# Two plain first chunks per up phase, and the cache roll spread over both layers of a decoder trunk

## The chip, the cores and the metric

The kernel runs on one core of a Trainium2 chip. The metric is the device time of one execution, in microseconds, given as the median of several runs. Engines: PE (TensorE, with its weight loads as PEld), DVE (VectorE), ACT (ScalarE), POOL (GpSimd), SP (SyncE, which issues most DMAs). Each engine works through its own instructions in order and waits at semaphores.

## What is computed

One step of a two-layer decoder trunk, for a prompt of 1024 tokens and 8 samples of 4 tokens, 1056 tokens in all. Each layer is a mixer (dilated attention and retention in the first, latent attention in the second), an output projection and a gated MLP with a convolution over tokens. The MLP, and one output that only moves data, are what matters here:

```
u = h @ w_up                       # h: 1056 x 1024 after RMSNorm, w_up: 1024 x 5632
gate, up = u[..., :2816], u[..., 2816:]
conv = 3-tap causal convolution of gate over tokens, per column
y = (silu(conv) * up) @ w_down     # 2816 x 1024
new_a_k_s, new_a_v_s = the old caches, shifted by 4 tokens   # (8, 2048, 8, 64) each
```

## The kernel before

**Tokens and chunks.** The 1056 tokens are three tiles of 352. The 2816 gate columns and the 2816 up columns are cut into 22 chunks of 128, numbered (g, s): groups g = 0 to 10, s = 0 or 1. The up phase of a layer goes through the chunks in this order. Every product is done in three passes, on a rounded part (hi) and a rest (lo) of each operand, so that float32 accuracy is kept: ACT makes hi by a copy, DVE makes lo by a subtraction (`make_hi` L854, `make_lo` L859).

**Plain and sum form.** A plain chunk (`up_tile`, L1075) is two parts (gate, up) x three tiles x 8 blocks of the inner dimension x 3 passes, 144 matmuls. In the sum form (`up`, L1102), the products of the first two token tiles with gate and up are formed from seven half-depth products (BANK_1 to BANK_7), in the manner of Strassen, and the third tile is done plainly: 11 steps of 12 matmuls. For it POOL forms four sums of weights per chunk (SUM_1 to SUM_4, in five operations, `form`, L867), and once per layer sums and differences of tokens ("turns", TURN_1 to TURN_4, L1345 to L1361 on POOL and L1518 on DVE). DVE puts the products together (`half`, L1457: L1471), scales them into the window (L1486, L1497, L1415), convolves (L1427, L1430, L1437), and after ACT's silu (L1243) scales and multiplies (L1442, L1452, L1453).

**Order on the engines.** The instructions of each engine are written out by hand for each chunk. While PE works on one chunk, ACT, DVE and POOL make the operands of the next one; an operand is overwritten after its last step on PE (`LAST_USE`, L762). The raw gate weights have one buffer for all chunks, the raw up weights two. SP loads the gate weights of the chunk after next (`load_gate`, L837, issued at L842) when four low parts of the next chunk are done and its five sums formed (`wait_gate_used`, L1019). In `half`, DVE takes its steps in order; the low part of the next chunk's GATE_1 stands between the first two additions (L1481), those of SUM_1, SUM_3 and UP_1 behind the convolution (L1499), and behind them the seventh addition (L1504), for which PE waits ahead of its fifth step (`combined(1, 7)`, L1143).

**The first chunks.** Chunk (0,0) is plain (`first_up`, L1085): gate tile and up tile in turn, into banks 0 to 2 and 3 to 5. Its tokens are split as the norm's tiles come (L519 on ACT, L525 on DVE). Behind the first gate tile stands the last sum of squares of the norm (`sums.sum(pe, 2, 6)`, L489 and L491), for which DVE adds the last projection tile (L655) and ACT squares it (L474). Chunk (0,1) is in the sum form already, with an order of its own (`ORDER_FIRST`, `first_half` L1522): POOL forms turns and sums for it from the moment the second projection tile has been added (L1343), and TURN_3 behind the plain chunk's last product (L1353 to L1361). PE waits ahead of (0,1)'s fifth step for all products of chunk (0,0) to be multiplied (L1145).

**The roll.** POOL issues the shifted copies of the caches from DRAM to DRAM, 4088 KB each, 8 for keys and 8 for values (`roll`, L3755, DMA at L3759). Before, all 16 lie in the first layer's up phase, one ahead of the sums of every chunk from (1,1) to (9,0), and POOL waits for each to land before it forms SUM_3 of that chunk:

```
with pool.Fori(0, DEC_BATCH) as i:
    roll.roll(pool, i, 0)
    refill(i + 1, 0, i + 1, 1, lambda: roll.wait_rolled(pool, i, 0))
    roll.roll(pool, i, 1)
    refill(i + 1, 1, i + 2, 0, lambda: roll.wait_rolled(pool, i, 1))
```

Of the kernel before, what the change touches and what calls it, by code (L numbers as in the profile page):

```python
# [39 lines left out]
KC = D_MODEL // P  # L40
# [713 lines left out]
class Mlp:  # L754
# [4 lines left out]
    ORDER_FIRST = (SUM_2, SUM_4, SUM_1, SUM_3, GATE_1, GATE_2, UP_1, UP_2)  # L759
# [55 lines left out]
    def round_of(self, g, s):  # L815

        return g * 2 + (self.call * (FC - 1) + s - 1)
# [102 lines left out]
    def __call__(self, layer, w_out, mix, gain, project, norm, restored, begun, roll=None, ahead=None, final=None):  # L920
# [73 lines left out]
        def groups(eng, body, looped=None):  # L994

            body(0, True, False)
            with eng.Fori(0, GROUPS - 2) as i:
                body(i + 1, False, False)
            body(LAST_GROUP, False, True)

        with nc.Block() as block:

            @block.sync
            def _(sp):
                def next_up(g, s, first):

                    if first:
                        sp.wait_ge(self.first_split, START + call + 1)
                        self.wait_up(sp, g, 1)
                    else:  # L1010
                        sp.wait_ge(self.w_split, START + (self.round_of(g, s) + 1) * 8)
                        sp.wait_ge(self.formed, START + (self.round_of(g, s) + 1) * 5)
                        if s == 0:
                            self.wait_up(sp, g, 1)
                        else:
                            self.wait_up(sp, g + 1, 0)
                    self.load_up(sp, g + 1, s)

                def wait_gate_used(g, s, first):  # L1019
                    sp.wait_ge(self.w_split, START + self.round_of(g, s) * 8 + (6 if first else 4))  # L1020
                    sp.wait_ge(self.formed, START + (self.round_of(g, s) + 1) * 5)
# [7 lines left out]
                def body(g, first, last):  # L1029
                    if first:  # L1030
                        sp.wait_ge(self.first_split, START + call + 1)
                        self.load_gate(sp, 0, 1)
                    if not last:
                        next_up(g, 0, first)
                    if not first:
                        keep(g - 1, 1)
                    if not last:
                        self.load_gate(sp, g + 1, 0, lambda: wait_gate_used(g, 1, first))
                        next_up(g, 1, False)
                        keep(g, 0)  # L1040
                        self.load_gate(sp, g + 1, 1, lambda: wait_gate_used(g + 1, 0, False))
# [7 lines left out]
                groups(sp, body)  # L1049

                wait_gate_used(LAST_GROUP, 1, False)
# [22 lines left out]
            def _(pe):  # L1074
                def up_tile(part, n):  # L1075
                    for k in range(KC):
                        if part == 0:
                            split.wait_split(pe, n, k)
                        for w, x in SPLIT:
                            mm = nc.tensor.matmul(c.bank[TILES * part + n][:, 0:TILE], operands[:, 2 * part + k // HALF, w, k % HALF, :],  # L1080
# [4 lines left out]
                def first_up():  # L1085
                    pe.wait_ge(self.first_split, START + call + 1)
                    for n in range(TILES):
                        up_tile(0, n)
# [3 lines left out]
                        up_tile(1, n)  # L1092
# [9 lines left out]
                def up(g, s, second):  # L1102
# [27 lines left out]
                    if not second:  # L1130
                        pe.wait_ge(self.copied, START + self.round_of(g, s))
# [12 lines left out]
                    if second:  # L1144
                        multiplied()  # L1145
# [3 lines left out]
                    turned_of(2)  # L1149
                    products(self.BANK_5, self.SUM_1, turns(self.TURN_1), True, True)  # L1150
# [31 lines left out]
                def body(g, first, last):  # L1182
                    if first:
                        first_up()
# [2655 lines left out]
```

## Time and profile before

| | |
|---|---|
| median of 3 runs | 3058.94 us (3054.68 to 3059.58) |
| the profiled execution | 3060.31 us, its span 3058.4 us |
| PE busy | 2842.8 us (93%) |
| DVE busy | 1863.8 us (61%) |
| ACT busy | 1053.0 us (34%) |
| POOL busy | 677.6 us (22%) |
| first layer's up phase, first matmul to the first of the down phase | 748.04 to 1300.85 us, 552.8 us |
| second layer's | 2285.21 to 2777.66 us, 492.5 us |

Times of the trace are microseconds from the start of the span. PE's row counts the time in which any matmul runs, at whatever clock the throttle grants (1.00 in the tables is the full 2.4 GHz). A share of the whole span says little here, since the two up phases differ by 60 us: the rows below are taken from single stretches.

### The profile page before, as it was taken

The numbers are of one execution on the slowest core, as the hardware profiler recorded it, in microseconds if no ns is written. First come the engines' busy times: TensorE is split into PE (matmuls) and PEld (weight loads), VectorE is DVE, ScalarE is ACT, GpSimd is POOL, SyncE is SP. The second block draws the span as 40 slices with busy tenths as digits, with TensorE's granted clock in tenths as the row PEclk, the third lists the DMA queues.
The fourth block names the chain that finished last, engine by engine and source line by source line (L and its number), as shares of the span: only waits on it lengthen the run. The fifth ranks groups of instructions, "written<-read, shape, count | busy, mean of one in ns | idle before, by whom it ended". The sixth has DMA issues, their size and how long they took to land. (4 is left out here: it accounts for less than half of the span.)

```text
span 3058.4 us, 52884 instructions
## 1 busy us (share of the span) xinstructions
PE 2842.8 (93%) x20722; PEld 2604.6 (85%) x20722; DVE 1863.8 (61%) x3319; ACT 1053.0 (34%) x1847; POOL 677.6 (22%) x482
## 2 busy tenths in 40 slices
PE   8999999888899888999989999988897999999998
PEld 7888899778888888999988666655797999999998
DVE  3445444545877777765553444468449888886555
ACT  4444311333322222245543333322223323334544
POOL 3101222004322223200121000034043333340001
PEclk9999999999999999999999999999898999999999
DMA  6121111751377775277742000157311222226776
GB/s 195 54 67 52 33 51 46 290 221 49 105 237 246 236 237 178 97 245 224 226 141 69 15 15 1 53 212 304 112 56 42 70 80 80 69 70 195 223 220 209
DMA packets 280684, 406.79 MB, mean 133 GB/s; under 512 B 21914, under 2 KB 218548, under 8 KB 272884
## 3 DMA queue, kind: packets, MB, share of 16 engines
q1 hardware_dynamic: 272056, 295.32, 30.2%
q0 software_dynamic: 8448, 108.93, 9.9%
q8 instruction: 131, 2.15, 0.3%
q14 instruction: 49, 0.40, 0.0%
HBM read 357.66 MB, written 112.19 MB: 154 GB/s over the span
## 5 line engine op out<-in xcount | busy, mean ns | idle before, releaser
L1098 PE MATMUL psum<-mlp_halves,mlp_operands 128*128 128x352 f32 x4032 | 685.1, 327 | 66.5 <-DVE mlp_combine L1471 39.5
L1098 PEld LDWEIGHTS psum<-mlp_halves,mlp_operands 128*128 128x128 f32 x4032 | 661.4, 192 | 74.0 <-DVE mlp_combine L1471 44.1
L1175 PE MATMUL psum<-mlp_ring 128*128 128x352 f32 x3168 | 517.9, 324 | 7.0 <-issue 4.4
L1175 PEld LDWEIGHTS psum<-mlp_ring 128*128 128x128 f32 x3168 | 511.0, 188 | 9.5 <-issue 7.4
L918 DVE TENSOR_TENSOR mlp_ring<-mlp_ring_whole,mlp_ring 128x864 fp32r<-128x864 f32 x264 | 286.0, 1090 | 207.0 <-ACT mlp_ring L912 205.5
L1866 PE MATMUL psum<-h_ab,w_in_halves 128*128 128x352 f32 x2016 | 340.5, 326 | 3.3 <-PEq L281 2.3
L1866 PEld LDWEIGHTS psum<-h_ab,w_in_halves 128*128 128x128 f32 x2016 | 321.8, 189 | 17.1 <-issue 10.9
L912 ACT CAST mlp_ring<-mlp_ring_whole 128x864 fp32r<-128x864 f32 x264 | 241.1, 915 | 274.1 <-DMA mlp_ring_whole<-products_spill 274.0
L1098 PE MATMUL psum<-mlp_turns,mlp_operands 128*128 128x352 f32 x1512 | 260.9, 321 | 0.0
L1098 PEld LDWEIGHTS psum<-mlp_turns,mlp_operands 128*128 128x128 f32 x1512 | 243.9, 188 | 0.0
L607 PE MATMUL psum<-mlp_halves,project_w 128*128 128x352 f32 x1152 | 188.9, 326 | 8.3 <-DVE project_w L635 8.3
L607 PEld LDWEIGHTS psum<-mlp_halves,project_w 128*128 128x128 f32 x1152 | 187.6, 191 | 9.0 <-DVE project_w L635 8.6
L857 ACT CAST mlp_operands<-mlp_operands_whole 128x512 fp32r<-128x512 f32 x168 | 103.5, 621 | 218.7 <-POOL mlp_operands_whole L877 70.2
L483 POOL TENSOR_TENSOR norm_temps<-norm_temps 128x352 f32<-128x352 f32 x54 | 67.1, 1261 | 481.0 <-ACT norm_temps L474 480.4
L857 ACT CAST mlp_operands<-mlp_raw 128x512 fp32r<-128x512 f32 x124 | 76.3, 617 | 247.1 <-PE psum L1098 148.1
L865 DVE TENSOR_TENSOR mlp_operands<-mlp_operands_whole,mlp_operands 128x512 fp32r<-128x512 f32 x168 | 130.5, 799 | 34.1 <-POOL mlp_operands_whole L880 34.1
L865 DVE TENSOR_TENSOR mlp_operands<-mlp_raw,mlp_operands 128x512 fp32r<-128x512 f32 x124 | 111.4, 900 | 50.5 <-ACT mlp_operands L857 50.4
L2165 POOL TENSOR_TENSOR w_in_halves<-w_in_raw,w_in_halves 128x1024 fp32r<-128x1024 f32 x27 | 64.2, 2378 | 310.4 <-ACT w_in_halves L2034 310.4
L1471 DVE TENSOR_TENSOR mlp_combine<-mlp_combine,psum 128x352 f32<-128x352 f32 x210 | 108.5, 517 | 39.6 <-PE psum L1098 37.6
L1243 ACT ACTIVATE conv<-conv 128x1072 f32<-128x1072 f32 x44 | 48.4, 1100 | 201.5 <-DVE conv L1437 201.5
L3565 PE MATMUL psum<-xT,ls_qT 32*32 32x256 f32 x1920 | 85.4, 417 | 18.0 <-DVE xT L3687 8.6
L3213 ACT ACTIVATE xT<-xT,mla_neg_max 128x128 f32<-128x128 f32 (+7 forms) x64 | 49.2, 769 | 149.5 <-DVE mla_neg_max L3303 149.5
(369 smaller groups left out, 4224.8 us busy)
## 6 DMA issues: line engine op xcount, KB each, us to landing
mlp_ring_whole<-in_w_down SPq DMA_DIRECT2D x264, 256.0 KB, 2.8
mlp_ring_whole<-products_spill SPq DMA_DIRECT2D x264, 176.0 KB, 3.6
mlp_raw<-in_w_up SPq DMA_DIRECT2D x66, 512.0 KB, 4.1
out_new_a_k_s<-in_cache_a_k POOLq DMA_DIRECT2D x8, 4088.0 KB, 15.1
out_new_a_v_s<-in_cache_a_v POOLq DMA_DIRECT2D x8, 4088.0 KB, 15.2
products_spill<-window SPq DMA_DIRECT2D x44, 528.0 KB, 4.0
w_in_raw<-in_w_in_ab SPq DMA_DIRECT2D x28, 512.0 KB, 4.5
mlp_raw_up<-in_w_up SPq DMA_DIRECT2D x22, 512.0 KB, 3.9
```

The lines of the kernel that those rows point to most:

```text
L483: self.c.nc.gpsimd.tensor_tensor(self.gather_to[:, n, :], self.gather_to[:, n, :], self.slot(o, n), ALU.add).then_inc(norm.gathered, 1)
L607: mm = nc.tensor.matmul(c.bank[self.bank_of(o, n)][:, 0:TILE], self.weights[o % 2][:, wx, k, :], self.halves[:, x, k, tokens_of(n)], start ...
L857: self.c.nc.scalar.copy(self.hi(operand), source).then_inc(self.w_hi, 1)
L865: self.c.nc.vector.tensor_tensor(self.lo(operand), source, self.hi(operand).bitcast(F32), ALU.subtract).then_inc(self.w_split, 1)
L912: self.c.nc.scalar.copy(slot[:, 0], self.ring_whole[q % self.RING][:, 1]).then_inc(self.ring_hi, 1)
L918: self.c.nc.vector.tensor_tensor(slot[:, 1], self.ring_whole[q % self.RING][:, 1], slot[:, 0].bitcast(F32), ALU.subtract).then_inc(self.ri ...
L1098: mm = nc.tensor.matmul(c.bank[bank][:, 0:TILE], operands[:, operand, w, k, :], tokens(x, k), start=begin and k + w + x == 0, stop=end and ...
L1175: mm = nc.tensor.matmul(c.bank[bank_set(at) + o][:, 0:TILE], slot[:, w, o * P:(o + 1) * P], slot[:, x, self.WIDE:], start=k + w + x == 0, ...
L1471: tt(out, one, two, ALU.add).then_inc(self.combined, 1)
L1866: mm = nc.tensor.matmul(c.bank[tile_bank(t)][:, 0:TILE], halves[ch % 2][:, x, j, :], h[:, y, j, tokens_of(n)], start=j + x + y == 0, stop= ...
L2165: nc.gpsimd.tensor_tensor(halves[ch % 2][:, 1].rearrange("p k n -> p (k n)"), raw[:, ch % 2].rearrange("p k n -> p (k n)"), halves[ch % 2] ...
L3565: mm = nc.tensor.matmul(c.bank[i][quarter(G % QUARTERS), 0:2 * HALF], qT[quarter(i), f, b, :], keys_T[G % TURNED_RING][quarter(i), f].rear ...
```

## The change

In both layers chunk (0,1) is computed plainly too, its split weights lying in the four operand slots of the sums. The up products of the two plain chunks go to banks 3, 5 and 7. The sums of tokens TURN_1 and TURN_2 wait on POOL for the third tile's norm. The sums of weights are formed first for chunk (1,0): SUM_2 and SUM_4 behind the last plain gate tile, TURN_3 behind the first plain up tile of chunk (0,1), SUM_1 and SUM_3 behind the last one. SP, ACT and DVE get an order of their own for the two plain chunks. The rolls are issued one per group, for groups 2 to 9, ahead of the sums of the group's second chunk: keys beside the first layer's up phase, values beside the second's. `groups` now runs a first and a second group by themselves and loops over eight.

```
+    ORDER_FIRST = (GATE_1, GATE_2, UP_1, UP_2, SUM_2, SUM_4, SUM_1, SUM_3)
+    ORDER_LAST_PLAIN = (1, 0, 2)
+    PLAIN_BANKS = ((0, 1, 2), (3, 5, 7))
...
     SP
+                def first():
+                    sp.wait_ge(self.first_split, START + call * 3 + 1)
+                    self.load_gate(sp, 0, 1)
+                    self.wait_up(sp, 0, 1)
+                    self.load_up(sp, 1, 0)
+                    sp.wait_ge(self.first_split, START + call * 3 + 2)
+                    self.load_gate(sp, 1, 0)
+                    sp.wait_ge(self.first_split, START + call * 3 + 3)
+                    self.wait_up(sp, 1, 0)
+                    self.load_up(sp, 1, 1)
+                    keep(0, 0)
+                    wait_gate_used(1, 0, 2)
+                    self.load_gate(sp, 1, 1)
...
     PE
+                def first():
+                    pe.wait_ge(self.first_split, START + call * 3 + 1)
+                    for n in range(TILES):
+                        up_tile(0, 0, n)
+                        if n == 0:
+                            pe.wait_ge(norm.rooted, START + sums.call * TILES + 1)
+                            sums.sum(pe, 2, 6)
...
+                        up_tile(0, 1, n)
+                    pe.wait_ge(self.first_split, START + call * 3 + 3)
+                    pe.wait_ge(self.gate_taken, START + (chunk(0, 0) + 1) * TILES)
+                    for n in range(TILES):
+                        up_tile(1, 0, n)
+                    pe.wait_ge(self.multiplied, START + (chunk(0, 0) + 1) * (TILES + 1))
+                    for n in self.ORDER_LAST_PLAIN:
+                        up_tile(1, 1, n)
...
                     combined(1, 7)
-                    if second:
-                        multiplied()
                     products(self.BANK_2, self.GATE_2, tokens(1, 0), True, True)
                     products(self.BANK_LAST_GATE, self.GATE_2, tokens(1, 2), False, True)
                     split_of(self.SUM_1)
                     turned_of(2)
+                    if second:
+                        multiplied()
...
     ACT
+                def first():
+                    self.wait_gate(act, 0, 1)
+                    nc.scalar.copy(operands[:, 4:6, 0]..., self.raw_gate...).then_inc(self.first_hi, 1)
+                    self.wait_up(act, 0, 1)
+                    nc.scalar.copy(operands[:, 6:8, 0]..., self.raw_up[1]...).then_inc(self.first_hi, 1)
+                    silu(0, 0)
+                    self.wait_gate(act, 1, 0)
+                    self.wait_up(act, 1, 0)
+                    act.wait_ge(self.up_ready, START + call * 2 * TILES + TILES)
+                    for operand in ORDER_FIRST[0:4]:
+                        make_hi(1, 0, operand)
+                    turn_high(self.TURN_2, self.turns_formed, call * 7 + 4)
+                    turn_high(self.TURN_1, self.turns_formed, call * 7 + 2)
+                    turn_high(self.TURN_4, self.fourth_formed, call + 1)
+                    refill(0, 1, 1, 0, ORDER_FIRST[4:6])
+                    silu(0, 1)
+                    turn_high(self.TURN_3, self.turns_formed, call * 7 + 7)
+                    refill(0, 1, 1, 0, ORDER_FIRST[6:8])
...
     POOL
-                pool.wait_ge(project.added, START + (project.chunks0 + KC - 1) * TILES + 2)
+                pool.wait_ge(norm.inverted, START + (sums.call + 1) * TILES)
...
+                def first_waits(operand):
+                    if operand in (self.SUM_2, self.SUM_4):
+                        pool.wait_ge(self.gate_ready, START + (call + 1) * 2 * TILES)
+                    else:
+                        if operand == self.SUM_1:
+                            form_third()
+                        pool.wait_ge(self.up_ready, START + (call + 1) * 2 * TILES)
+
+                self.form(pool, 1, 0, first_waits)
...
+                group(1)
+                with pool.Fori(0, DEC_BATCH) as i:
+                    roll.roll(pool, i, call)
+                    refill(i + 2, 0, i + 2, 1, lambda: roll.wait_rolled(pool, i, call))
+                    refill(i + 2, 1, i + 3, 0)
                 refill(LAST_GROUP, 0, LAST_GROUP, 1)
...
     DVE
+                def plain_gates(s, before_last):
+                    for n in range(TILES - 1):
+                        dve.wait_ge(self.gate_ready, START + (call * 2 + s) * TILES + n + 1)
+                        take_gate(s, n, c.bank[self.PLAIN_BANKS[0][n]])
+                    before_last()
+                    dve.wait_ge(self.gate_ready, START + (call * 2 + s + 1) * TILES)
+                    take_last_gate(s, c.bank[self.PLAIN_BANKS[0][TILES - 1]])
...
+                def first():
+                    banks = [c.bank[b] for b in self.PLAIN_BANKS[1]]
                     old_gates(0, 0, True)
+                    plain_gates(0, split_second)
+                    convolve(0, 0, True)
+                    scale_conv(0, 0)
+                    multiply(0, 0, banks, lambda n: ...)
+                    low(*ORDER_FIRST[0:4])
                     form_fourth()
                     dve.wait_ge(self.fourth_formed, START + call + 1)
                     turn_low(self.TURN_2, 1)
                     turn_low(self.TURN_1, 2)
                     turn_low(self.TURN_4, 3)
+                    old_gates(0, 1, True)
+                    plain_gates(1, lambda: None)
+                    convolve(0, 1, True)
+                    low(self.SUM_2, self.SUM_4)
+                    scale_conv(0, 1)
+                    multiply(0, 1, banks, lambda n: ...)
                     turn_low(self.TURN_3, 4)
+                    low(self.SUM_1, self.SUM_3)
```

Here `split_second` is the two DVE subtractions that make the low parts of chunk (0,1)'s gate and up weights, and `low` makes those of chunk (1,0).

## Rows read from the trace of the kernel before

**Rows 1.** Chain that ended last: start us, length us, what; second layer's up phase

```profile
2341.21 430.04 PE psum L1098 x2688
```

**Rows 2.** Busy time by stretch: stretch and length, engines (instructions), granted clock, DMA share, GB/s

```profile
748.04:818.86 70.82, 49.32 (x282) 47.71 (x281) 66.32 (x75) 23.12 (x38) 34.34 (x17) 0.86 0.12 43
818.86:840.22 21.36, 21.15 (x134) 20.86 (x133) 11.09 (x18) 5.55 (x9) 7.65 (x6) 1.00 0.60 206
840.22:866.03 25.81, 22.94 (x132) 22.65 (x133) 19.81 (x35) 6.77 (x12) 7.61 (x6) 0.93 0.76 250
1207.23:1237.03 29.80, 24.19 (x135) 23.90 (x134) 26.48 (x45) 6.65 (x12) 8.60 (x5) 0.89 0.23 71
1237.03:1258.01 20.98, 20.98 (x134) 20.98 (x133) 17.76 (x32) 6.41 (x10) 7.94 (x5) 1.00 0.24 76
```

**Rows 3.** Waits of PE, first layer's up phase: total us, times, longest us

```profile
PE psum L1098 <- DVE mlp_combine L1471: 39.5, 16, 5.6
PE psum L1098 <- DVE window L1453: 12.4, 1, 12.4
PE psum L491 <- ACT norm_temps L474: 9.1, 1, 9.1
```

**Rows 4.** Timeline of PE, second layer's start: start us, length us, [idle before]

```profile
2341.21 6.47 PE L1098 MATMUL psum<-mlp_halves,mlp_operands 128*128 128x352 f32 x24 [12.43 <-DVE window L1453]
```

**Rows 5.** Timelines of DVE, then POOL, first layer's start

```profile
749.69 11.25 DVE L525 SCALAR_TENSOR_TENSOR mlp_halves<-xT,gains_sb,mlp_halves 128x352 fp32r<-128x352 f32 x6
...
766.15 3.95 DVE L525 SCALAR_TENSOR_TENSOR mlp_halves<-xT,gains_sb,mlp_halves 128x352 fp32r<-128x352 f32 x8
...
747.20 2.70 POOL L1347 TENSOR_TENSOR mlp_turns_whole<-mlp_turns_whole,gains_sb 128x1408 f32<-128x1408 f32 x1
```

**Rows 6.** Instructions on tile conv: ns minimum/median/maximum, first and last start us

```profile
L1427 DVE TENSOR_SCALAR conv<-window,taps_sb x44: 836/839/3732, 784.2 to 2772.8; 128x1072 f32<-128x1072 f32 x44
L1430 DVE SCALAR_TENSOR_TENSOR conv<-window,taps_sb,conv x44: 1333/1335/4191, 787.9 to 2773.7; 128x1072 f32<-128x1072 f32 x44
```

**Rows 7.** DMA issues of L842, 1208 to 1215 us: time to landing

```profile
DMA to landing us min/median/max: 3.8/3.8/3.8
```

**Rows 8.** Instructions of L1518, of L1513, of tile mlp_raw (2350 to 2750 us): ns minimum/median/maximum

```profile
L1518 DVE SCALAR_TENSOR_TENSOR mlp_turns_whole<-xT,gains_sb,mlp_turns_whole x8: 572/576/584, 773.4 to 2312.0; 128x352 f32<-128x352 f32 x8
...
L1513 DVE TENSOR_TENSOR mlp_turns<-mlp_turns_whole,mlp_turns x6: 1616/1618/1626, 775.5 to 2315.7; 128x1408 fp32r<-128x1408 f32 x6
...
L865 DVE TENSOR_TENSOR mlp_operands<-mlp_raw,mlp_operands x58: 678/684/1552, 2358.2 to 2747.1; 128x512 fp32r<-128x512 f32 x58
...
L882 POOL TENSOR_TENSOR mlp_operands_whole<-mlp_raw x10: 1292/1292/1293, 2349.7 to 2727.4; 128x512 f32<-128x512 f32 x10
```

**Rows 9.** Timeline of all engines around the first roll

```profile
814.62 0.75 POOL L3759 DMA_DIRECT2D out_new_a_k_s<-in_cache_a_k  x1
...
814.78 0.37 SPq L842 DMA_DIRECT2D mlp_raw<-in_w_up  x1
...
832.30 0.62 ACT L857 CAST mlp_operands<-mlp_raw 128x512 fp32r<-128x512 f32 x1 [10.79 <-DMA mlp_raw<-in_w_up]
...
842.07 0.39 SPq L842 DMA_DIRECT2D mlp_raw<-in_w_up  x1
...
845.62 1.33 DVE L1430 SCALAR_TENSOR_TENSOR conv<-window,taps_sb,conv 128x1072 f32<-128x1072 f32 x1 [0.17 <-DVE conv L1427]
...
851.00 5.66 PE L1098 MATMUL psum<-mlp_halves,mlp_operands 128*128 128x352 f32 x24 [2.87 <-DVE mlp_combine L1471]
```

**Rows 10.** Timeline of all engines in the chunk behind the last roll

```profile
1209.05 0.37 SPq L842 DMA_DIRECT2D mlp_raw<-in_w_up  x1
...
1212.50 1.33 DVE L1430 SCALAR_TENSOR_TENSOR conv<-window,taps_sb,conv 128x1072 f32<-128x1072 f32 x1 [0.16 <-DVE conv L1427]
...
1216.25 3.43 DVE L865 TENSOR_TENSOR mlp_operands<-mlp_operands_whole,mlp_operands 128x512 fp32r<-128x512 f32 x2
...
1220.76 3.60 PE L1098 MATMUL psum<-mlp_halves,mlp_operands 128*128 128x352 f32 x11 [5.61 <-DVE mlp_combine L1471]
```

More of the change, by code:

```diff
@@ L815, in round_of @@
     def round_of(self, g, s):
-        return g * 2 + (self.call * (FC - 1) + s - 1)
+        return g * 2 + (self.call * (FC - 2) + s - 2)
     def wait_step(self, eng, g, s, step):
@@ L918, in ring_low, with __call__ @@
         self.c.nc.vector.tensor_tensor(slot[:, 1], self.ring_whole[q % self.RING][:, 1], slot[:, 0].bitcast(F32), ALU.subtract).then_inc(self.ring_split, 1)
-    def __call__(self, layer, w_out, mix, gain, project, norm, restored, begun, roll=None, ahead=None, final=None):
+    def __call__(self, layer, w_out, mix, gain, project, norm, restored, begun, roll, ahead=None, final=None):
         c, nc, d = self.c, self.c.nc, self.c.d
@@ L992, in bank_set, with groups @@
             return 4 * (at % 2)
[L994 to L999, printed above, removed]
+        def groups(eng, first, second, body):
+            first()
+            second()
+            with eng.Fori(0, GROUPS - 3) as i:
+                body(i + 2, False)
+            body(LAST_GROUP, True)
         with nc.Block() as block:
@@ L1278, in body, with group @@
+                def group(g, second, last):
+                    copy_first(g, 0, second)
+                    refill(g, 0, g, 1, ORDER[0:7])
+                    silu(g, 0)
+                    refill(g, 0, g, 1, ORDER[7:8])
+                    copy_first(g, 1, False)
                     if not last:
@@ L1302, in _ @@
                 sums.root(act, 2, 6)
-                groups(act, body)
+                groups(act, first, lambda: group(1, True, False), lambda g, last: group(g, False, last))
                 def take_tail(r):
@@ L1576, in _ @@
                     nc.vector.memset(window[s][:, 0:2], 0.0)
-                groups(dve, body)
+                groups(dve, first, lambda: group(1, False), group)
                 for q in range(4, QS):
@@ L3802, in trunk @@
                 latent_samples(c, mix, q_lat, q_rs, c_new, krT, c_rows, latent_weights.at, project, d["w_o_c"][0], pages)
-            mlp(1, d["w_o_c"][0], mix, 3, project, norm, 2, True, ahead=final.load, final=final)
+            mlp(1, d["w_o_c"][0], mix, 3, project, norm, 2, True, roll, ahead=final.load, final=final)
 _INS = ["x_prompt", "x_sample", "cache_a_k", "cache_a_v", "state_ret", "cache_c_kv", "cache_k_rope",
```

173 lines of the change are left out of this document (61 added, 112 removed).

## The prediction

> **What bounds the kernel now.** I read the views in this order: PE's waits over the first layer's up phase, the same stretch of the second layer as a timeline, each wait's neighbourhood on DVE and POOL, and busy time by stretch. In the up phase TensorE is the bound wherever nothing makes it wait: in the second layer it runs 2688 products in one piece of 430.04 us, 0.160 us each [rows 1]. A chunk in the sum form is 11 steps of 12 products, and an undisturbed one takes 20.98 us [rows 2]. The losses stand in two places. At the **start** PE waits 9.1 us for ACT's last square (L474) and 12.4 us for DVE's last product (L1453) [rows 3], in the second layer 12.43 us for L1453 again [rows 4]. Beside the **rolls** it waits 39.5 us in 16 pieces for DVE's L1471 [rows 3], which only the first layer has.
>
> Behind the 9.1 us is DVE slowed by POOL: six L525 take 11.25 us while POOL forms turned tokens, eight take 3.95 us when it is still [rows 5]. Behind the 12.4 us is the same thing: the convolution's L1427 and L1430 take 3.73 and 4.19 us at worst, 0.84 and 1.34 at the median [rows 6]. DVE operations with both inputs in SBUF, and the L1427 kind, take turns with POOL's, one for one; those that read PSUM do not slow.
>
> **The change part by part.** All clock times below are the first layer's; the second layer's start has the same gaps.
>
> *Start, removed.* POOL's turns move behind the third norm, so the splits of the second tile run at 0.5 us: the 9.1 us go, and only about 0.1 is left. The order on PE becomes 288 plain products (46.1 us) and two pairs for the sums (about 1): the first sum-form chunk (1,0) is due 47 us after the first gate tile, at 795. Before, it began at 70.82 us [rows 2], after 276 products. The 12 more products (1.9 us) are in that figure.
>
> *Start, added.* PE waits for the first chunk's gates to be taken and its products to be multiplied before it reuses banks. POOL's four turn operations (2.7 us each alone [rows 5]) now lie beside the splits of the second chunk's weights and the first convolution; taking turns, I get the multiply done some 35 us after the first gate tile, 1 us before PE asks. I cost this at nothing; the cover is the three gate tiles of the second chunk. On SP, the loads of gate (1,0) and up (1,1) now stand behind the second split, and the load of gate (1,1) behind the spill of chunk (0,0) and all five sums; each of these loads is 3.8 us [rows 7] and its user, POOL or ACT, is later still in this schedule. ACT's two copies of the second chunk's weights stand ahead of its silu, while PE does the first chunk.
>
> What is late next: the sums for (1,0) may only be formed after the second chunk's three gate tiles, 36 us after the first gate tile (784), because they overwrite its weights; DVE has the low parts, the fourth turn, three turn splits and the second convolution to do in just that stretch, and SUM_2's low part stands behind the convolution. DVE's own work from there to SUM_2: three low parts of 0.7, four L1518 of 0.57, three L1513 of 1.62, L1427, L1430 and L1437, of L1430's form (3.5 together), small copies 0.5, SUM_2 0.7: some 14 us [rows 6, 8]. POOL's in the same time: five sums of 1.3 [rows 8] and three third-turn operations, of L1347's shape and a little over its 2.7 [rows 5], 15 us. One for one they add: 29 us, to 813. PE wants SUM_2 at 797.5, after the first step. It waits 15 to 16 us in all, part of it before the first step for the taken gate. With 2 us of lower clock behind it (PE busy in the row of the start in [rows 2] is 49.3 us for 277 products of 0.160, 5 us over, behind two stalls) the start costs 47 + 15.5 + 2 = 64.5 instead of 70.8. I take **6 us gained per layer, 12 in all**. The bounds: all of the wait hidden gives 23 per layer; POOL and DVE colliding in one more turn operation and the low clock lasting gives 0.
>
> *Rolls, removed.* From 818.86 to 1237.03 stand 17 chunks that take 418.2 us; 17 of 20.98 are 356.7 [rows 2]. The 16 rolls in a row thus cost 61.5 us, 3.8 each. **-61.5.**
>
> *Rolls, added.* Eight per layer, one to every second chunk, sixteen as before. Here lies the choice: not 3.8 each, since in a row of rolls each lateness is carried on and paid once, while a lone roll pays going in and coming out. Both are in the trace. Going in: the first roll is issued at 814.62, the gate load at 814.78, and ACT gets the data at 832.30, 17.5 us later [rows 9] where 3.8 is usual [rows 7]. DVE, in order, stands before the low part of GATE_1; the chunk of the roll itself loses only 0.4 us (21.36), the next one loses 4.8 (25.81) [rows 2]. In that next chunk the following load is issued 1.85 us after its start and L1430 runs at +5.4 [rows 9]. Coming out: after the last roll, the chunk from 1207.23 has its load at +1.82 and L1430 at +5.27 [rows 10], the same state to 0.15 us, but no roll beside the load. So it lands in 3.8 us, POOL starts its sums at once, and they take turns with DVE's convolution: L865 twice in 3.43 us, and PE waits 5.61 us instead of 2.87 [rows 9, 10]. That chunk takes 29.80, with a granted clock of 0.89 where an undisturbed one has 1.00, and the one behind it 20.98 [rows 2]. A lone roll is then 21.36 + 29.80 - 2 x 20.98 = 9.2 us. How long the lower clock lasts behind such a stall varies (busy PE 22.94 and 24.19 in the two disturbed chunks [rows 2]), so I take 0.6 off: 8.6. **16 x 8.6 = +138.** The bounds: 21.36 + 25.81 - 41.96 = 5.2 without POOL's collision, 9.2 with all of it. The second layer's rolls meet the same loop, so I price them the same. SP's loads and spills beside them are those of the first layer's loop; POOL's wait for the landing ends before it needs SUM_3, as before.
>
> *Sum*, against the profiled execution's own 3060.31 (its span is 3058.4, and 1.9 lie around it): -61.5 + 138 - 12 = +64, 3124; the median of the runs is 1.4 lower, so **3123 us**.
>
> **The rivals.**
> First, the lone roll is absorbed and the kernel is *faster*. Place: the gate load beside the roll. If it lands before ACT and DVE ask for it, no lateness starts. ACT's idle time before 832.30 is 10.79 us [rows 9], so it asked at 821.5, and the point of decision is a landing within 6.7 us of the issue; from there the loss falls to the 0.4 of the chunk itself. Time: -61.5 + 6 - 12 = -67, 2991. For it: two chunks have 7 us of slack on DVE. Against: the one lone first roll in the trace lands its load after 17.5. The Trainium skill (DMA: Bandwidth & Descriptors, Queues, rings and completion order) says that each DMA engine takes turns between the queues that have work, a packet at a time; read as equal shares that would land the load in about 8 us and give nearly this time, and the trace's 17.5 does not agree with equal shares. Chance 0.12.
>
> Second, coming out is milder: POOL's sums miss DVE's convolution by a shift of a microsecond. Then 5.2 per roll: -61.5 + 83 - 12 = +10, 3068. For it: the disturbed chunks before it show no collision; against: their loads were all held by the next roll. Chance 0.13.
>
> Third, the start works fully, 23 us per layer, with the rolls as forecast: -61.5 + 138 - 46 = +30, 3089. For it: the waits named are one DVE queue, and a few operations that fall between two of POOL's would shorten it; against: the worst cases of [rows 6] show each of them blocked. Chance 0.10.
>
> That the change does not do what it says is no case: fewer rolls per layer and other first chunks follow from the code.
>
> **How the numbers follow.** Forecast 0.65, rivals 0.12, 0.13, 0.10. The forecast's own range: rolls 7.2 to 9.2, start gain 18 to 0 per layer: +18 to +86, 3077 to 3145. The second rival with a good start (-24, 3035) reaches below; the range that leaves out the first rival and a little on each side is 3040 to 3148. A measurement of this kernel can tell about 0.2%, 6 us. Faster: the first rival and about half of the second, 0.19. Within 0.2%: 0.04. Slower: 0.77.
>
> **What would show it.** In the changed trace: the wait for L474 gone from PE's list; a wait before the second step of chunk (1,0) of about 7 us and one before its first; the wait of L491 below 1 us; in both layers, from the third group on, chunks of about 21.4 and 29 us in turn, eight pairs per layer, PE waiting 5 to 6 us for L1471 in every second one; gate loads of 15 to 17 us beside each roll and of 4 us between. Wrong: chunks that all stay near 21 us (first rival), pairs of 21.4 and 26 (second), no wait in chunk (1,0) (third).

## The result, and the profile after

The changed kernel takes 3104.35 us (median of 4 runs, 3100.86 to 3108.89), beside 3059.26 for the kernel before in the same runs: a ratio of 1.0149, 95% interval 1.0129 to 1.0168. It is slower by 45 us, 1.5%, as forecast in sign and mechanism (3123), and within the range. The profiled execution took 3108.89 us, 48.6 more than that of before.

Where these 48.6 lie: the first layer's up phase now takes 547.5 us (748.67 to 1296.14) in place of 552.8, the second's 546.0 (2281.93 to 2827.89) in place of 492.5. That is -5.3 and +53.5, 48.2 together. The rest of the program takes the same time within 0.4 us.

The waits of PE in the first layer's up phase, then in the second layer's (total us, times, longest us):

```profile
PE psum L1116 <- DVE mlp_combine L1495: 45.0, 8, 5.8
PE psum L1116 <- issue: 5.1, 1, 5.1
PE psum L1116 <- DVE mlp_operands L867: 5.0, 1, 5.0
...
PE psum L1116 <- DVE mlp_combine L1495: 44.1, 8, 5.7
PE psum L1116 <- DVE mlp_operands L867: 5.2, 1, 5.2
PE psum L1116 <- issue: 5.1, 1, 5.1
```

Against [rows 3]: the waits for the last square (9.1) and for the last product (12.4) are gone. In the start there are two waits of 5 us instead. The wait for the seventh addition (now L1495, then L1471) has become 8 waits of 5.6 in each layer, where before only the first layer had it, 16 of 2.5.

The start of the first layer, timelines of PE and DVE:

```profile
748.85 2.96 DVE L525 SCALAR_TENSOR_TENSOR mlp_halves<-xT,gains_sb,mlp_halves 128x352 fp32r<-128x352 f32 x6
...
753.67 42.40 PE L1089 MATMUL psum<-mlp_halves,mlp_operands 128*128 128x352 f32 x264
...
800.51 0.94 DVE L1434 TENSOR_TENSOR window<-psum,norm_scale 128x352 f32<-128x352 f32 x2
...
801.12 1.34 PE L1116 MATMUL psum<-mlp_halves,mlp_operands 128*128 128x352 f32 x4 [5.05 <-issue]
...
809.04 1.28 DVE L867 TENSOR_TENSOR mlp_operands<-mlp_operands_whole,mlp_operands 128x512 fp32r<-128x512 f32 x2
...
809.77 3.89 PE L1116 MATMUL psum<-mlp_turns,mlp_operands 128*128 128x352 f32 x12 [4.96 <-DVE mlp_operands L867]
```

The six splits of the norm that took 11.25 us beside POOL's turns [rows 5] take 2.96, and the plain products run in one piece of 42.40. The wait put down to "issue" ends 0.6 us after DVE begins to take the second chunk's gates (800.51): PE waits for the first of them to be taken (`taken(1, 1)`), since its first step writes that bank again. The next ends with the first sum's low part.

Around the first roll, timeline of all engines:

```profile
848.08 0.69 POOL L3798 DMA_DIRECT2D out_new_a_k_s<-in_cache_a_k  x1
...
848.23 0.37 SPq L844 DMA_DIRECT2D mlp_raw<-in_w_up  x1
...
864.87 0.62 ACT L859 CAST mlp_operands<-mlp_raw 128x512 fp32r<-128x512 f32 x1 [9.89 <-DMA mlp_raw<-in_w_up]
...
878.65 2.00 POOL L877 TENSOR_TENSOR mlp_operands_whole<-mlp_raw 128x512 f32<-128x512 f32 x1 [6.39 <-DMA mlp_raw<-in_w_up]
...
881.92 3.42 DVE L867 TENSOR_TENSOR mlp_operands<-mlp_operands_whole,mlp_operands 128x512 fp32r<-128x512 f32 x2
...
886.43 1.83 PE L1116 MATMUL psum<-mlp_halves,mlp_operands 128*128 128x352 f32 x5 [5.33 <-DVE mlp_combine L1495]
```

It is the pattern of [rows 9] going in and of [rows 10] coming out, one roll after the other: the load issued 0.15 us behind the roll reaches ACT 16.6 us later (the sixteen of both layers land after 16.4 to 17.7), and one chunk on POOL's sums fall into DVE's convolution and lows. The chunk of the roll and the one behind it, busy time by stretch (stretch and length, PE, PEld, DVE, ACT, POOL, granted clock, DMA share, GB/s):

```profile
852.33:873.32 20.99, 20.99 (x135) 20.99 (x134) 11.66 (x19) 6.10 (x10) 7.14 (x5) 1.00 0.62 212
873.32:901.56 28.24, 22.91 (x133) 22.63 (x133) 25.92 (x44) 6.11 (x11) 9.05 (x6) 0.88 0.29 94
```

The roll's own chunk loses nothing. The next loses 7.3: 5.33 of waiting and 1.93 of PE running longer for the same work, at a mean granted clock of 0.88: right behind the wait five products take 1.83 us, at the lower level of 1.2 GHz, where twelve take 2.07 before it, at 2.4.

### The profile page after: what moved, and what is told of

Its sections match the earlier page's. It is cut to its first block and busy times, and to the rows that moved or that the text cites. A ratio compares the mean times of both kernels' runs of the same rounds, so it can differ in the third digit from the quotient of the medians.

```text
span 3107.3 us, 52590 instructions
## 1 busy us (share of the span) xinstructions
PE 2867.4 (92%) x20746; PEld 2630.0 (85%) x20746; DVE 1874.3 (60%) x3293; ACT 1042.3 (34%) x1833; POOL 675.9 (22%) x472
## 5 line engine op out<-in xcount | busy, mean ns | idle before, releaser
L1116 PE MATMUL psum<-mlp_halves,mlp_operands 128*128 128x352 f32 x3840 | 673.3, 334 | 99.7 <-DVE mlp_combine L1495 89.1
L1116 PEld LDWEIGHTS psum<-mlp_halves,mlp_operands 128*128 128x128 f32 x3840 | 651.8, 198 | 105.5 <-DVE mlp_combine L1495 93.7
L1116 PE MATMUL psum<-mlp_turns,mlp_operands 128*128 128x352 f32 x1440 | 252.1, 324 | 10.1 <-DVE mlp_operands L867 10.1
L1116 PEld LDWEIGHTS psum<-mlp_turns,mlp_operands 128*128 128x128 f32 x1440 | 235.3, 190 | 10.9 <-DVE mlp_operands L867 10.9
L867 DVE TENSOR_TENSOR mlp_operands<-mlp_operands_whole,mlp_operands 128x512 fp32r<-128x512 f32 x160 | 162.0, 1033 | 34.0 <-POOL mlp_operands_whole L882 34.0
L867 DVE TENSOR_TENSOR mlp_operands<-mlp_raw,mlp_operands 128x512 fp32r<-128x512 f32 x120 | 94.8, 794 | 115.0 <-ACT mlp_operands L859 114.3
L1495 DVE TENSOR_TENSOR mlp_combine<-mlp_combine,psum 128x352 f32<-128x352 f32 x200 | 103.6, 518 | 35.1 <-PE psum L1116 32.8
```

Of the source, the lines that this page charges most:

```text
L867: self.c.nc.vector.tensor_tensor(self.lo(operand), source, self.hi(operand).bitcast(F32), ALU.subtract).then_inc(self.w_split, 1)
L1116: mm = nc.tensor.matmul(c.bank[bank][:, 0:TILE], operands[:, operand, w, k, :], tokens(x, k), start=begin and k + w + x == 0, stop=end and ...
L1495: tt(out, one, two, ALU.add).then_inc(self.combined, 1)
```

## The experiments

**Each part alone.** Rolls only (from the kernel before) and start only (from the changed kernel):

```diff
# rolls alone: the kernel before
-        roll.roll(pool, i, 0)
-        refill(i + 1, 0, i + 1, 1, lambda: roll.wait_rolled(pool, i, 0))
-        roll.roll(pool, i, 1)
-        refill(i + 1, 1, i + 2, 0, lambda: roll.wait_rolled(pool, i, 1))
+        roll.roll(pool, i, call)          # both layers, groups 2 to 9
+        refill(i + 2, 0, i + 2, 1, lambda: roll.wait_rolled(pool, i, call))
+        refill(i + 2, 1, i + 3, 0)
# start alone: the changed kernel, layer 1 (layer 2: no rolls)
-        roll.roll(pool, i, call)
+        roll.roll(pool, i, 0)
         refill(i + 2, 0, i + 2, 1, ...)
+        roll.roll(pool, i, 1)
-        refill(i + 2, 1, i + 3, 0)
+        refill(i + 2, 1, i + 3, 0, ...)
```

> The kernel before with the one part alone: each layer's up phase rolls eight caches, one beside each of its third to tenth pair of chunks, at the very places of the changed kernel; the start of a layer stays as it was. Theory (a roll by itself, issued 0.15 us ahead of a gate load, holds that load back until the roll has landed, and the next chunk pays): the 17 chunks in a row lose their 61.5 us and sixteen lone rolls cost 8.1 each, 129 us as the changed kernel's chunks have it: 3059 - 61 + 129 = 3127 us. Rival (the loss of the changed kernel comes from its start, or only from start and rolls together): the rolls cost here what they did, or less, 2998 to 3060 us.

> The changed kernel with its start alone: all sixteen caches are rolled in the first layer, one ahead of each chunk, as in the kernel before; the second layer rolls none. Theory (the start gives 9 to 10 us a layer, and the coming out of a row of rolls is paid once): 3059 - 20 = 3040 us, within 5. Rival (the two parts hinder each other, or the sums formed later cost in the chunks behind): 3055 us or more.

Measured: rolls alone 3128.42 us, ratio 1.0225 (1.0203 to 1.0246); start alone 3035.11, ratio 0.9927 (0.9900 to 0.9954); the kernel before beside them 3060.8. So the rolls cost 67.6 by themselves and the start gives 25.7. Taken from the changed kernel's side it is the same: with the start in place the rolls add 69.2 (3104.35 - 3035.11), with the rolls in place the start gives 24.1. The parts add up and do not hinder each other; both theories hold, both rivals fall.

**The roll behind the gate load.** GpSimd issues the roll when the next chunk's gate load has landed (`behind` runs in `form`, right after its wait for that load) and waits for it one chunk later:

```diff
-        roll.roll(pool, i, call)
-        refill(i + 2, 0, i + 2, 1, lambda: roll.wait_rolled(pool, i, call))
-        refill(i + 2, 1, i + 3, 0)
+        refill(i + 2, 0, i + 2, 1, behind=lambda: roll.roll(pool, i, call))
+        refill(i + 2, 1, i + 3, 0, rolled=lambda: roll.wait_rolled(pool, i, call))
```

> The changed kernel with each roll issued by GpSimd only when the next chunk's gate load has landed, some 4 us later, and waited for one chunk later; nothing else moves. Theory (what costs is the gate load that is issued just behind the roll and lands with it): the roll of 16 us is over about when the following gate load is issued, so most of the 129 us goes: 2975 to 3000 us, with loads of about 4 us and no wait of TensorE of over 2 us for the seventh addition. Rival (a 4 MB transfer beside the up phase costs by itself, whatever load it meets): about 3104 us, within 15.

Measured: 2973.91 us, ratio 0.9722 (0.9701 to 0.9744), just under the theory's 2975 to 3000; the rival falls. Timeline of this kernel:

```profile
846.41 0.37 SPq L844 DMA_DIRECT2D mlp_raw<-in_w_up  x1
...
851.60 0.68 POOL L3799 DMA_DIRECT2D out_new_a_k_s<-in_cache_a_k  x1 [5.26 <-DMA mlp_raw<-in_w_up]
...
856.44 0.62 ACT L859 CAST mlp_operands<-mlp_raw 128x512 fp32r<-128x512 f32 x1 [3.27 <-PE psum L1118]
...
867.51 0.39 SPq L844 DMA_DIRECT2D mlp_raw<-in_w_up  x1
```

The roll is issued 5.2 us behind the load instead of 0.15 ahead of it, and lands 15.7 later (867.3), 0.2 us before the next gate load is issued. In the first layer no gate load from the first roll on takes more than 5.0 us. The roll still meets other transfers: the up load issued into it (L848) lands after 12.2 to 13.9 us in place of 3.8 to 4.0, and the first spill after 15.0. Neither makes PE wait. ACT no longer waits for data: it takes the load when PE's last use of GATE_1 ends, 10.0 us after the issue. From the first roll to the last there is not one wait of PE in 293 us, where the changed kernel takes 352 for the same seven pairs. Windows from the first roll to the last of layer 1, this kernel, then the changed one (columns as above):

```profile
851.60:1144.75 293.15, 293.15 (x1846) 293.15 (x1845) 246.47 (x434) 88.64 (x140) 115.63 (x78) 1.00 0.54 176
```

```profile
848.08:1199.77 351.69, 312.11 (x1850) 309.73 (x1849) 266.50 (x435) 85.44 (x140) 113.91 (x78) 0.94 0.45 147
```

The difference splits here into waiting, 39.6 us (351.69 - 312.11), and PE's busy time, 19.0 more for the same products at a clock of 0.94: 5.7 and 2.7 us a roll.

**Half rolls, and no rolls.** Two transfers of 2 MB per cache, one behind each chunk's gate load; and a kernel in which the rolls are left out:

```diff
# half rolls
-        refill(i + 2, 0, i + 2, 1, behind=lambda: roll.roll(pool, i, call))
-        refill(i + 2, 1, i + 3, 0, rolled=lambda: roll.wait_rolled(pool, i, call))
+        refill(i + 2, 0, i + 2, 1, ..., lambda: roll.roll(pool, i, call, 0))   # first 1022 rows
+        refill(i + 2, 1, i + 3, 0, ..., lambda: roll.roll(pool, i, call, 1))   # last 1022 rows
# no rolls
-        roll.roll(pool, i, call)
-        refill(i + 2, 0, i + 2, 1, lambda: roll.wait_rolled(pool, i, call))
-        refill(i + 2, 1, i + 3, 0)
+        group(i + 2)
```

> The changed kernel with each cache rolled in two transfers of 2 MB, one beside each chunk of the pair, each issued when that chunk's successor has its gate load. Theory: a half of about 8 us ends well ahead of the next gate load, so what the rolls cost is near nothing: 3059 - 61 - 20 = 2978 us, within 6, and not above the kernel whose whole rolls follow the gate load. Rival (every transfer costs its own coming in and out, however placed): twice as many transfers cost twice as much, 3104 us or above.

> The changed kernel with the sixteen cache transfers and their waits left out: the rolled rows of the two caches are not written. It is the floor for the placing of the rolls. Theory (rolls that follow the gate load cost next to nothing): 2965 to 2980 us, not over 10 below the kernel whose rolls follow the gate load (2974). Rival (a 4 MB transfer also costs where it meets no gate load, by its traffic beside the up loads and the spills): 2950 us or less.

Measured: half rolls 2977.77 us, ratio 0.9726 (0.9705 to 0.9746); no rolls 2976.88, ratio 0.9739 (0.9723 to 0.9755). The three kernels cannot be told apart. Sixteen transfers of 4 MB, or 32 of 2 MB, cost nothing that can be measured when no gate load is issued into them; the number of transfers and their traffic are free here, and so are the up loads and spills that they hold back. What costs is holding the gate load, and the next two runs show from what size on.

**How large a transfer ahead of the load may be.** The place of the changed kernel, with half and with a quarter of each cache:

```diff
-        pool.dma_start(dst[bass.ds(i, 1), 0:A_BUF - DEC_SEQ]...
+        pool.dma_start(dst[bass.ds(i, 1), 0:(A_BUF - DEC_SEQ) // 2]...     # or // 4
```

> The changed kernel with each transfer cut to half a cache, 2044 KB, the second half of the rolled rows left out and not written; its place ahead of the gate load stays. A half lands about 8.4 us after its issue. Theory (the load lands with the transfer ahead of it, and the pair of chunks can take up a lateness within limits): the load lands after some 9 to 10 us, 3 us past the point of 6.7 at which ScalarE asks; the pair has some slack left, so it costs 0 to 3 us a roll: 2977 to 3025 us. Rival (the load shares equally with the transfer, and what costs is the traffic): half the bytes cost half of the 8.1 us, 3041 us, within 8.

> The changed kernel with each transfer cut to a quarter of a cache, 1022 KB, three quarters of the rolled rows left out and not written. Theory: the load lands some 5 to 7 us after its issue, about when ScalarE asks, and nothing is late: 2977 us, within 6, as without rolls. Rival (cost in proportion to the bytes): a quarter of 129 us, 3009 us.

Measured: 2976.50 us, ratio 0.9721 (0.9705 to 0.9737), and 2977.55, ratio 0.9725 (0.9709 to 0.9742): both cost nothing. POOL's wait for the landing stays here where the changed kernel has it, so it is not the later wait that took the cost away above. The lines give the time to landing of the gate load behind the first roll, for a quarter, a half and a whole:

```profile
DMA to landing us min/median/max: 6.9/6.9/6.9
```

```profile
DMA to landing us min/median/max: 9.5/9.5/9.5
```

```profile
DMA to landing us min/median/max: 16.6/16.6/16.6
```

Without a roll in the way a load lands after 3.5 to 3.9 us in the changed kernel. In each case the load lands with the transfer ahead of it or shortly behind it (the first quarter itself takes 6.9, the half 9.3, the whole 15.8), never before. Over both layers the held loads land after 6.6 to 7.0 us, 9.5 to 10.8 and 16.4 to 17.7. So the cost does not grow from the start: up to 10.8 us is free, 16.4 and more costs 8. ACT's own turn at 10.0 us, read above, is no sharp limit: at 10.8 ACT took the load 0.8 us late, and PE still had no wait for the seventh addition. Where between 10.8 and 16.4 the cost begins was not measured. A cost in proportion to the bytes, 3041 for the half and 3009 for the quarter, is excluded.

**Sums kept out of the backlog.** The changed kernel, with GpSimd's sums waiting until VectorE has split UP_1 of the chunk before:

```diff
         def refill(g, s, next_g, next_s, rolled=None, behind=None):
+            if behind is None:
+                behind = lambda: pool.wait_ge(self.w_split, START + self.round_of(g, s) * 8 + 7)
```

> The changed kernel with GpSimd's sums for a chunk held, from the third group on, until VectorE has split the seventh operand of the chunk before; in a chunk on time that has long happened, in a late one it keeps the sums out of VectorE's backlog. In the changed kernel the two then take turns: a copy of 16 columns takes 1.03 us in place of 0.17 and a pair of lows 3.42 in place of 1.3, 2.9 in all. Theory (the late load is the cause, and the sharing adds 2.9 to each of sixteen waits of 5.6): the waits for the seventh addition fall to about 2.7 us, and the time to 3104 - 46 = 3058 us, within 12. Rival 1 (the sharing is harmless, the late load is all): 3100 us or more. Rival 2 (the sharing is the whole cause, a late load would be absorbed without it): no such waits, 2985 us or less.

Measured: 3035.10 us, ratio 0.9930 (0.9911 to 0.9948). That is 69 us instead of the theory's 46, and short of the second rival's 2985: the time lies outside all three forecasts. Waits of PE for the seventh addition in the first layer (total us, times, longest us), the timeline of DVE and PE in the chunk behind the first roll, and the window from the first roll to the last:

```profile
PE psum L1118 <- DVE mlp_combine L1499: 17.4, 8, 2.7
```

```profile
879.41 1.29 DVE L867 TENSOR_TENSOR mlp_operands<-mlp_operands_whole,mlp_operands 128x512 fp32r<-128x512 f32 x2
...
881.78 4.08 PE L1118 MATMUL psum<-mlp_halves,mlp_operands 128*128 128x352 f32 x24 [1.90 <-DVE mlp_combine L1499]
```

```profile
846.87:1162.62 315.75, 300.19 (x1851) 296.75 (x1850) 275.34 (x427) 85.69 (x140) 109.68 (x78) 0.99 0.49 163
```

The pair of lows is back from 3.42 to 1.29. Behind the first roll of each layer the load is nearly as late as before: it lands after 15.8 and 16.0 us, for 16.6 and 17.7 in the changed kernel. The chunk behind it loses 2.2 and 2.4 us there, for 7.3 and 8.7. Behind the later rolls the comparison is less clean. With the sums held, the second roll goes out 3 us ahead of its gate load (891.30 and 894.31), not 0.15, and the later loads land after 13.2 to 14.7 us. PE's waits are no shorter for that: 1.90 us behind the first roll, 2.0 to 2.7 behind the later ones of that layer.

Per roll, against the 293.15 of above, 2.2 us of waiting are left (15.6 in 7) and 1.0 of longer busy time, where the changed kernel has 5.7 and 2.7. The waiting fell by 3.4 (2.9 expected), the longer busy time by 1.7, at a granted clock of 0.99 for 0.94: with the shorter wait most of the low clock behind it goes too, which no forecast counted. By the medians 3.6 us a roll are left ((3035.1 - 2976.9) / 16, the floor as in the kernel without rolls), and the collision that the late load brings about, with the clock behind it, makes most of the other 4.5. How much of these 4.5 the less late later loads gave was not measured by itself.

**Rolls in a row.** Eight rolls per layer in eight chunks in a row (groups 2 to 5), then none:

```diff
-        with pool.Fori(0, DEC_BATCH) as i:
-            roll.roll(pool, i, call)
-            ...
+        with pool.Fori(0, DEC_BATCH // 2) as i:
+            for s in range(2):
+                roll.roll(pool, i * 2 + s, call)
+                refill(i + 2, s, i + 2 + s, 1 - s, lambda: roll.wait_rolled(pool, i * 2 + s, call))
+        with pool.Fori(0, DEC_BATCH // 2) as i:
+            group(i + 2 + DEC_BATCH // 2)
```

> The changed kernel with each layer's eight caches rolled in eight chunks in a row (groups three to six) in place of eight every second chunk; the number, size and issue of the rolls stay. Theory (within a row a roll costs 3.8 us, because VectorE stays behind and is not made to catch up, and the coming out is paid once a row, some 4 to 9 us): 2976 + 16 x 3.8 + 2 x 4 to 9 = 3045 to 3055 us. Rival (each roll costs what its held load costs, wherever it stands): 3104 us, within 10.

Measured: 3036.97 us, ratio 0.9930 (0.9915 to 0.9946); over the floor of 2976.88 that is 60 us for sixteen rolls, 3.8 each with the coming out, half of what they cost one by one. The time lies 8 us under the theory's 3045 to 3055; the rival's 3104 falls. First and last roll of the first layer, timeline of POOL:

```profile
849.84 0.69 POOL L3800 DMA_DIRECT2D out_new_a_k_s<-in_cache_a_k  x1
...
1019.24 0.52 POOL L3800 DMA_DIRECT2D out_new_a_k_s<-in_cache_a_k  x1
```

Seven chunks lie between, 24.2 us each; without a roll a chunk takes 20.9 (293.15 / 14). Within a row a roll costs 3.3, and some 4 us per layer are left for coming out. The same transfers cost more when they stand apart.

**The start in another order.** Two attempts on the kernel whose rolls follow the gate load, at the two waits of 5 us. In the first, DVE takes the second chunk's gates and the sums' lows earlier; in the second, POOL also makes the third turn only behind DVE's second convolution:

```diff
# first, in short: DVE's order behind the plain lows (ACT rounds SUM_2 and SUM_4 ahead of the fourth turn)
-        form_fourth(), T2, T1, T4 low, old_gates, plain_gates(1), convolve, low(SUM_2, SUM_4), scale, multiply, T3 low, low(SUM_1, SUM_3)
+        old_gates, plain_gates(1), form_fourth(), T2 low, low(SUM_2, SUM_4), convolve, T1 low, scale, multiply, T4 low, low(SUM_1), T3 low, low(SUM_3)
# second, besides, in short (the last lows: SUM_1, SUM_3, T3, T4; PE waits for three turns ahead of its product with T3)
+        pool.wait_ge(self.conv_done, START + self.chunk(0, 1) + 1)   # ahead of the third turn, now behind SUM_1 and SUM_3
```

> The kernel whose rolls follow the gate load, with VectorE's work at a layer's start in another order: the second chunk's plain gates are taken as soon as they stand, ahead of the fourth turn; the lows of the first two sums come right behind the low of the second turn; the first and fourth turns' lows go behind the second chunk's convolution, and the last sums' lows between the turns; ScalarE rounds the two sums ahead of the fourth turn. Theory (the two waits of 5 us in each layer's start are VectorE's order): most of the 20 us of both layers goes, less a wait of up to 3 us that comes instead ahead of the product with the first turn: 2955 to 2965 us. Rival (VectorE's amount of work up to the second chunk's product is what binds, so the waits only move to the later products): 2970 us or more.

> The reordered start, with GpSimd's three subtractions for the third turn held until VectorE has convolved the second chunk, and its last two sums made ahead of them; VectorE splits these sums ahead of the third and fourth turns, and TensorE's product with the third turn waits for three turns in place of four. Theory (the wait of 8 to 9 us is VectorE sharing with GpSimd: its convolution of the second chunk takes 11.4 us at the start, 3.7 in a chunk on time): the convolution falls to about 4 to 6 us, the wait of 8.6 splits into two of 1 to 5 us, and a layer gains 3 to 6: 2958 to 2966 us. Rival (the third turn, which now comes 5 to 8 us later, is late by as much as the convolution gains): 2969 us or more.

> The kernel whose rolls follow the gate load once more, beside the one above on the same chip, so that their difference of under half a per cent can be read: 2971 to 2977 us.

Measured: 2970.98 us, ratio 0.9712 (0.9697 to 0.9726), for the first; 2974.75, ratio 0.9723 (0.9708 to 0.9739), for the second; 2977.10, ratio 0.9735 (0.9719 to 0.9750), for the kernel with the start as it was. These cannot be told apart, so neither theory came and both rivals stand. The waits only moved, as the timeline of the first attempt, then of the second shows:

```profile
797.14 3.75 DVE L1452 TENSOR_SCALAR conv<-window,taps_sb 128x1072 f32<-128x1072 f32 x1
...
800.92 4.18 DVE L1455 SCALAR_TENSOR_TENSOR conv<-window,taps_sb,conv 128x1072 f32<-128x1072 f32 x1
...
817.24 3.89 PE L1118 MATMUL psum<-mlp_turns,mlp_operands 128*128 128x352 f32 x12 [8.60 <-DVE mlp_operands L867]
```

```profile
794.73 0.83 DVE L1453 TENSOR_SCALAR conv<-window,taps_sb 128x1072 f32<-128x1072 f32 x1
...
802.20 4.21 POOL L1383 TENSOR_TENSOR mlp_whole<-mlp_turns,mlp_halves 128x1408 f32<-128x1408 f32 x1
...
803.24 3.21 DVE L1469 TENSOR_TENSOR conv<-conv,norm_scale 128x32 f32<-128x32 f32 x1
...
807.86 5.99 DVE L867 TENSOR_TENSOR mlp_operands<-mlp_operands_whole,mlp_operands 128x512 fp32r<-128x512 f32 x2
```

In the first, PE runs without a wait from 797.03 on, and then waits 8.6 us for SUM_1's low. In the second the convolution's first step is back at 0.83 us, but now POOL's third turn meets the scaling and the lows: 3.21 us for an operation on 32 columns (0.19 alone), 5.99 for a pair of lows (1.29 alone). PE's waits are 1.0, 4.1 and 4.2. In all three orders the same work of POOL meets the same DVE, and PE waits 8.6 to 10.2 us in the first layer's start.

The version to keep is the changed kernel with its rolls behind the gate load: it beats both, the kernel before by 2.7%.

## Why the prediction was right

*Lone rolls, +138 (8.6 each): right.* Eight groups take 401.0 us in the first layer and 399.7 in the second, where eight undisturbed pairs take 335.7 (16 x 20.98): 129 over, 8.1 a roll. PE's first products of chunk (2,0) and behind the last pair, first layer, then second:

```profile
852.33 2.07 PE L1116 MATMUL psum<-mlp_halves,mlp_operands 128*128 128x352 f32 x12
...
1253.30 2.07 PE L1116 MATMUL psum<-mlp_halves,mlp_operands 128*128 128x352 f32 x12
...
2385.31 2.07 PE L1116 MATMUL psum<-mlp_halves,mlp_operands 128*128 128x352 f32 x12
...
2785.05 2.07 PE L1116 MATMUL psum<-mlp_halves,mlp_operands 128*128 128x352 f32 x12
```

Of the composition, going in cost next to nothing in the roll's own chunk (20.98 to 21.20 in the first layer; 0.4 was taken) and the next lost 7.0 to 9.0 (8.8 was composed). The mechanism is shown in both halves: moving the roll by 5 us takes the cost away, and keeping POOL out of DVE's backlog takes away about half of it (69 of 129 us, part of which may belong to the less late loads of that kernel).

*Paid once in a row: right.* Eight in a row cost 3.8 each with their coming out, lone ones 8.1.

*Rolls removed, -61.5: right*, by the sum of the parts: the changed kernel without rolls takes 2976.9, and 3059.3 - 61.5 - 19.6 is 2978.2.

*Start, +6 a layer: the term that was mis-sized.* Taken to the start of chunk (2,0), less two undisturbed chunks, the first layer's start costs 61.7 us for the forecast 64.5. Against the kernel before that is 9.1 us gained in the first layer and 10.4 in the second, 19.6 together for the forecast 12; the runs of the start alone give 25.7 with an interval of 14 to 31. The step that failed is "it waits 15 to 16 us in all": it waits 10.0. The plain products take 47.4 us (47 forecast), and products that run longer behind the waits make up some 4 (2 forecast). PE was ready at 796.07 and not 795, and SUM_2's low was begun at 809.04. The forecast added DVE's and POOL's work in full, 29 us to 813; DVE needed 25, from 784.62 to the end of that low, so some 4 us of the two ran side by side. That the waits would be these two, and that they come from taking turns, was right: three turn splits of 1.62 us each alone [rows 8] took 7.73 beside POOL, and the convolution's last step took its 1.32 as soon as POOL had ended (807.78):

```profile
789.83 7.73 DVE L1537 TENSOR_TENSOR mlp_turns<-mlp_turns_whole,mlp_turns 128x1408 fp32r<-128x1408 f32 x3
...
805.49 2.29 POOL L886 TENSOR_TENSOR mlp_operands_whole<-mlp_raw 128x512 f32<-128x512 f32 x1
...
807.79 1.32 DVE L1461 SCALAR_TENSOR_TENSOR conv<-window,taps_sb,conv 128x1072 f32<-128x1072 f32 x1
```

No order tried took the waits away.

*Sum.* +64 was forecast for the profiled execution and +48.6 came: of the 16 between them 8 come from the rolls (16 x 0.5) and 7.6 from the start. Both terms erred the same way, so nothing cancelled by luck.

*The first rival's point of decision was wrong*, though its time was not needed. "A landing within 6.7 us" was read from ACT's idle time ahead of the cast. But an idle time names the releaser that came last and hides the one that would have come next: ACT was also waiting for PE's last use of GATE_1, which ends 10.0 us after the load's issue. Landings after 9.5 to 10.8 us cost nothing.

That same rival leaned on equal shares for the two queues. The stretch of the first roll has these packets (queue, kind: packets, MB, share of 16 engines):

```profile
q0 software_dynamic: 80, 4.19, 32.2%
q1 hardware_dynamic: 3264, 2.11, 20.8%
```

A roll's packet is 52 KB on average, the other queue's 0.65 KB. The Trainium skill (DMA: Bandwidth & Descriptors, Queues, rings and completion order) has the engines take turns packet by packet. With packets 80 times as large on one side, turns give the small queue next to nothing until the roll is over, so the rule, read by packets and not by bytes, and with the profile's packets taken for the page's, agrees with the load landing with the roll at three sizes. Packet sizes were not varied, and another bottleneck shared by the two transfers is not excluded, so this cause is argued and not shown.

## What to carry to other kernels

A background transfer on another queue costs by which load is issued into it: issue it right behind the landing of the load that the loop waits for, and size it to end before the next one is issued; here that turned 129 us into nothing. Made small enough (a half here), it was free ahead of that load too. Spreading such disturbances out can be dearer than bunching them, where each one pays for coming out. And before taking an idle time as slack, look up what the instruction would have waited for next.

## What was not expected

Most of the cost of a late load was not lateness itself. It was DVE and POOL taking turns when both caught up at once, and the low clock behind the longer wait: behind the first roll of each layer, 5.1 of 7.3 us and 6.3 of 8.7. One wait on POOL, 3104.35 to 3035.10 us, takes these away while that load stays nearly as late as it was. The Trainium skill (SBUF — State Buffer, Terms) calls the pair of ports of DVE and GpSimd an exclusive lock held for the whole instruction; the trace agrees: in the second attempt at the start the 32 columns that took 3.21 us end at 806.45, when POOL's operation of 4.21 us does (806.41).

The clock does not follow the length of a wait alone. In the kernel with the sums held, the first five pairs of the first layer have waits of 1.90 to 2.36 us, and the 24 products behind them take 4.08 to 4.09 us, close to the 3.98 of 24 ahead of a wait. The next two pairs have waits of 2.00 and 2.67, and the same 24 products take 5.66 and 5.37, in chunks with a mean granted clock of 0.93. What decides between the two is not shown.
